# Two more pairs of projections as seven products of quarters, their weight sums made by accumulating transfers

### Which function is being tuned?

```python
p = jnp.einsum('bsd,de->bse', h, w_in[l])
c_val, c_gate, c_og, ts, r_og, g_conv, g_rwkv = jnp.split(p, SPLITS, axis=-1)
# _conv_branch
u = val * jax.nn.sigmoid(gate)
u = _causal_depthwise_conv(u, conv_k, conv_b)          # 31 taps
u = _layernorm(u, ln_g, ln_b, LN_EPS)
y_conv = (jax.nn.silu(u) * jax.nn.silu(og)) @ w_o
# _rwkv7_branch: token shift, scan over time per head, norm per head, then
y_rwkv = (o.reshape(bsz, seq, D_RWKV) * jax.nn.silu(og)) @ w_o
# joined
m = jax.nn.sigmoid(g_conv) * y_conv + jax.nn.sigmoid(g_rwkv) * y_rwkv
x = x + gate[:, None, :] * jnp.einsum('bsd,de->bse', m, w_out[l])
return _rmsnorm(x, final_g)
```

### What was edited?

`VAL` with `GATE` (pairs 1 to 7) and `OGP` with `ROG` (pairs 0 to 6) are computed in the same seven products as `GCP` with `GRP`. The three weight sums of each such pair of projections, and the sum that stands in the odd slot, are no longer made by VectorE: SyncE loads the pieces (three of 256 KB), and GpSimd issues four accumulating transfers of 256 KB, two from DRAM and two from SBUF. The sums of the value pair lie in the memory of `x`, which is stored to DRAM before the loop and loaded back in its last pair. Signs of the sums differ, so some gates come out negated, and the scale of their tanh is negated as well. The quarters are added up by VectorE into `vraw` and `oraw`, from where ScalarE and VectorE read them; the convolution's taps are cut differently around these sums, and `FILL` is shorter.

```diff
-FILL = (0, 12, 11, 12, 11, 13, 13)
-FILL_FIRST = (14, 9, 9, 10, 10, 10, 10)
+FILL = (0, 11, 11, 11, 11, 11, 11)
+FILL_FIRST = (13, 8, 9, 9, 9, 9, 9)
...
+        oraw = carve(4, P)
+        osum = [carve(512) for _ in range(2)] + [adaA[:, 2 * D + 512:]]
...
+        PAIR_OF = {"o": (OGP, ROG), "g": (GCP, GRP), "v": (VAL, GATE)}
+        vraw = view3(x[:, 1, 512:], P)
+        SUMS = {"o": osum, "g": bs, "v": [x[:, 0, 0:512], x[:, 0, 512:], x[:, 1, 0:512]]}
...
                 if w in (GCP, GRP) and q < LAST:
                     e.wait_ge(*dve.upto(f"bq11.{q}" if w == GCP else f"bq1221.{q}"))
+                elif w in (VAL, GATE) and q:
+                    e.wait_ge(*dve.upto(f"vq11.{q}" if w == VAL else f"vq1221.{q}"))
+                elif w in (OGP, ROG) and q < LAST:
+                    e.wait_ge(*dve.upto(f"oq11.{q}" if w == OGP else f"oq1221.{q}"))
...
+        def own_pair(e, what, q):
+
+            even, odd = PAIR_OF[what]
+            one, two = {"g": gate_banks_of, "o": output_banks_of, "v": value_banks_of}[what](q)
+            s2, s3, s4 = SUMS[what]
             low, high = hT[:, 0:4, :], hT[:, 4:8, :]
...
+            first, second = slot[even], slot[odd]
+            parts = ((one, 0, first[:, 0:512], low[:, :, tokens(0)]), (one, 1, first[:, 512:], high[:, :, tokens(0)]), (one, 2, s2, bt[1]),
+                     (two, 0, second[:, 0:512], bt[0]), (two, 1, s3, bt[2]), (two, 2, s4, high[:, :, tokens(1)]), (two, 3, second[:, 512:], bt[3]))
...
                 if n == 2:
                     e.wait_ge(*dve.upto("bt4"))
-                    e.wait_ge(*dve.upto(f"bs4.{q}"))
+                    e.wait_ge(*added[what][1].upto(f"sum2.{q}"))
                 if n == 3:
-                    read_out(e, PLACE[GRP, q] - 2)
+                    e.wait_ge(*added[what][0].upto(f"sum1.{q}"))
+                    read_out(e, PLACE[odd, q] - 2)
+                if n == 4:
+                    e.wait_ge(*added[what][2].upto(f"sum3.{q}"))
+                if n == 5:
+                    e.wait_ge(*added[what][3].upto(f"sum4.{q}"))
...
             if j < LAST:
-                for w in NEXT:
+                yield from own_pair(e, "v", j + 1)
+                for w in (K_, R_, V_):
                     yield from projection(e, w, j + 1)
-                for w in (OGP, ROG):
-                    yield from projection(e, w, j)
-                yield from own_gate_pair(e, j)
+                yield from own_pair(e, "o", j)
+                yield from own_pair(e, "g", j)
...
+            def first_value_sums(q):
+
+                e.wait_ge(*act.upto(f"vp1.{q}"))
+                e.tensor_tensor(vraw[:, 0:4:3, :], vraw[:, 1:2, :].to_broadcast([P, 2, P]), value_banks_of(q)[0][:, 1:3, :],
+                                ALU.add).then_inc(*dve.step(f"vq11.{q}"))
+
+            def other_value_sums(q):
+
+                two = value_banks_of(q)[1]
+                e.wait_ge(*pe.upto(f"p{GATE}.{q}"))
+                e.wait_ge(*dve.upto(f"vq11.{q}"))
+                e.tensor_tensor(vraw[:, 1:3, :], vraw[:, 3:4, :].to_broadcast([P, 2, P]), two[:, 0:2, :], ALU.add).then_inc(*dve.step(f"vu43.{q}"))
+                e.wait_ge(*dve.upto(f"vu43.{q}"))
+                e.tensor_tensor(vraw[:, 3, :], vraw[:, 2, :], two[:, 0, :], ALU.add).then_inc(*dve.step(f"vq22.{q}"))
+                e.wait_ge(*dve.upto(f"vq22.{q}"))
+                e.tensor_tensor(vraw[:, 1:3, :], vraw[:, 1:3, :], two[:, 2:4, :], ALU.add).then_inc(*dve.step(f"vq1221.{q}"))
...
             if more:
-                slice_sum(0)
                 dve_decays(e, j + 1)
...
+        def slice_additions(e, what, j):
+
+            even, odd = PAIR_OF[what]
+            s2, s3, s4 = SUMS[what]
+            from_odd = a["w_rwkv"][j * NR + odd, :, :]
+            s1 = slot[odd][:, 0:512]
+            e.wait_ge(*in_slot[odd].upto(f"rw{odd}.{j}"))
+            e.dma_start(s1, from_odd[:, 512:], accum_op=ALU.add).then_inc(*added[what][0].step(f"sum1.{j}"))
+            e.wait_ge(*in_sum[what][1].upto(f"a11.{j}"))
+            e.dma_start(s3, from_odd[:, 0:512], accum_op=ALU.add).then_inc(*added[what][2].step(f"sum3.{j}"))
+
+        def later_additions(e, what, j):
+
+            even, odd = PAIR_OF[what]
+            s2, s3, s4 = SUMS[what]
+            s1 = slot[odd][:, 0:512]
+            e.wait_ge(*in_sum[what][0].upto(f"a11.{j}"))
+            e.wait_ge(*added[what][0].upto(f"sum1.{j}"))
+            e.dma_start(s2, s1, accum_op=ALU.add).then_inc(*added[what][1].step(f"sum2.{j}"))
+
+        def last_additions(e, what, j):
+
+            s2, s3, s4 = SUMS[what]
+            e.wait_ge(*in_sum[what][2].upto(f"a12.{j}"))
+            e.wait_ge(*added[what][1].upto(f"sum2.{j}"))
+            e.dma_start(s4, s2, accum_op=ALU.add).then_inc(*added[what][3].step(f"sum4.{j}"))
+
         def pool_rwkv(e, j):
 
+            if j == 0:
+                for additions in (slice_additions, later_additions, last_additions):
+                    additions(e, "v", 1)
             e.wait_ge(*act.upto(f"N.{j}"))
...
             e.tensor_tensor(Zs[j % 2], Nt, each(cst2_of("first")), ALU.mult).then_inc(*pool.step(f"Z0.{j}"))
+            if j < LAST:
+                for additions in (slice_additions, later_additions, last_additions):
+                    for what in "og":
+                        additions(e, what, j)
+            if j < LAST - 1:
+                for additions in (slice_additions, later_additions, last_additions):
+                    additions(e, "v", j + 2)
             e.wait_ge(*dve.upto(f"taps.{j}"))
...
+            def load_sums(what, j):
+                if j == (what == "v"):
+                    e.wait_ge(*pe.upto("lora"))
+                even, (s2, s3, s4) = PAIR_OF[what][0], SUMS[what]
+                src = a["w_rwkv"][j * NR + even, :, :]
+                e.dma_start(s2, src[:, 0:512]).then_inc(*in_sum[what][0].step(f"a11.{j}"))
+                e.dma_start(s3, src[:, 0:512]).then_inc(*in_sum[what][1].step(f"a11.{j}"))
+                e.dma_start(s4, src[:, 512:]).then_inc(*in_sum[what][2].step(f"a12.{j}"))
...
+                e.dma_start(x_dram.ap()[t * P:(t + 1) * P, :], x[:, t, :]).then_inc(*to_x.step(f"x.{t}"))
+            load_projection(VAL, 1)
+            load_projection(GATE, 1)
+            e.wait_ge(*to_x.upto("x.1"))
+            load_sums("v", 1)
```

More of the change, by code:

```diff
@@ L166, in build @@
         in_ada = [tally(f"loads_into_ada{n}", 16) for n in range(2)]
+        in_sum = {w: [tally(f"loads_into_sum{n}_{w}", 16) for n in range(3)] for w in "ogv"}
+        added = {w: [tally(f"additions_into_sum{n}_{w}", 16) for n in range(4)] for w in "ogv"}
+        to_x = tally("stores_to_x", 16)
         to_g = tally("stores_to_g", 16)
@@ L1033, in gate_banks_of, with output_banks_of, value_banks_of @@
             return [view3(bank[PLACE[w, q] % 2][:, :], P) for w in (GCP, GRP)]
-        def own_gate_pair(e, q):
-            one, two = gate_banks_of(q)
+        def output_banks_of(q):
+            return [view3(bank[PLACE[w, q] % 2][:, :], P) for w in (OGP, ROG)]
+        def value_banks_of(q):
+            return [view3(bank[PLACE[w, q] % 2][:, :], P) for w in (VAL, GATE)]
+        def own_pair(e, what, q):
+            even, odd = PAIR_OF[what]
+            one, two = {"g": gate_banks_of, "o": output_banks_of, "v": value_banks_of}[what](q)
+            s2, s3, s4 = SUMS[what]
             low, high = hT[:, 0:4, :], hT[:, 4:8, :]
-            first, second = (slot[w] for w in (GCP, GRP))
-            parts = ((one, 0, first[:, 0:512], low[:, :, tokens(0)]), (one, 1, first[:, 512:], high[:, :, tokens(0)]), (one, 2, bs[0], bt[1]),
-                     (two, 0, second[:, 0:512], bt[0]), (two, 1, bs[1], bt[2]), (two, 2, bs[2], high[:, :, tokens(1)]), (two, 3, second[:, 512:], bt[3]))
+            first, second = slot[even], slot[odd]
+            parts = ((one, 0, first[:, 0:512], low[:, :, tokens(0)]), (one, 1, first[:, 512:], high[:, :, tokens(0)]), (one, 2, s2, bt[1]),
+                     (two, 0, second[:, 0:512], bt[0]), (two, 1, s3, bt[2]), (two, 2, s4, high[:, :, tokens(1)]), (two, 3, second[:, 512:], bt[3]))
             for n, (out, at, w, rhs) in enumerate(parts):
                 if n == 0:
-                    e.wait_ge(*in_slot[GCP].upto(f"rw{GCP}.{q}"))
-                    read_out(e, PLACE[GCP, q] - 2)
+                    e.wait_ge(*in_slot[even].upto(f"rw{even}.{q}"))
+                    read_out(e, PLACE[even, q] - 2)
                 if n == 2:
                     e.wait_ge(*dve.upto("bt4"))
-                    e.wait_ge(*dve.upto(f"bs4.{q}"))
+                    e.wait_ge(*added[what][1].upto(f"sum2.{q}"))
                 if n == 3:
-                    read_out(e, PLACE[GRP, q] - 2)
+                    e.wait_ge(*added[what][0].upto(f"sum1.{q}"))
[4 more added lines that the diff above has]
+                    e.wait_ge(*added[what][3].upto(f"sum4.{q}"))
                 for k in range(4):
@@ L1053, in own_gate_pair @@
```

(121 more changed lines are left out.)

24 lines of the change are left out of this document (13 added, 11 removed).

### Where does the old version spend its time?

How to read it: one execution, slowest core, us unless ns; L and a number is a source line. 1 busy time by engine, 2 the same in 40 slices (tenths; PEclk the granted TensorE clock), 3 DMA queues, 4 the chain that set the end, 5 groups by cost and what they waited for, 6 DMA issues and landing times.

```text
span 1050.2 us, 22114 instructions
## 1 busy us (share of the span) xinstructions
PE 1038.9 (99%) x9080; PEld 904.0 (86%) x9080; DVE 777.4 (74%) x1738; ACT 251.3 (24%) x674; POOL 127.2 (12%) x174
## 2 busy tenths in 40 slices
PE   9999999999999999999999999999999999999997
PEld 8899999999988599999645988898898989887983
DVE  4599898888743477777657788767878778777875
ACT  4142333314300110010001432323223232324101
POOL 1000000000055211100250010010100001010052
PEclk9999999999999999999999999999999999999999
DMA  8797475733377356565455333333333322161261
GB/s 270 239 342 228 161 254 193 229 139 122 130 240 231 140 82 241 196 196 175 183 198 203 101 101 102 101 102 101 105 103 97 121 82 81 42 242 42 82 161 40
DMA packets 72310, 162.71 MB, mean 155 GB/s; under 512 B 18929, under 2 KB 33169, under 8 KB 72210
## 3 DMA queue, kind: packets, MB, share of 16 engines
q1 hardware_dynamic: 71202, 159.67, 46.2%
q10 hardware_dynamic: 1008, 1.63, 0.5%
HBM read 160.17 MB, written 1.11 MB: 154 GB/s over the span
## 4 chain that ended last, share of the span: by engine, by line
PE 95%; DVE 3%; DMA 1%; issue 0%; ACT 0%; POOL 0%; DVEq 0%; ACTq 0%; POOLq 0%
PE bank L866 28%; PE bank L1026 18%; PE bank L497 11%; PE bank L937 6%; PE bank L1052 4%; PE bank L871 2%; PE bank L798 2%; PE bank L841 2%; PE bank L1198 2%; PE bank L1210 2%; PE bank L1367 2%; PE bank L1089 1%; PE bank L999 1%; PE bank L1005 1%; PE bank L575 1%; PE bank L528 1%
## 5 line engine op out<-in xcount | busy, mean ns | idle before, releaser
L1026 PE MATMUL bank<-hT,slots 128*128 128x256 f32 x896 | 204.9, 382 | 0.0
L1026 PEld LDWEIGHTS bank<-hT,slots 128*128 128x128 f32 x896 | 167.6, 190 | 23.3 <-issue 0.3
L866 PE MATMUL bank<-hT,slots 128*128 128x128 f32 x896 | 111.3, 276 | 0.5 <-DVE arena L2045 0.5
L866 PEld LDWEIGHTS bank<-hT,slots 128*128 128x128 f32 x896 | 105.4, 192 | 1.4 <-issue 1.4
L2541 DVE SCALAR_TENSOR_TENSOR arena<-padA,par,arena 128x256 f32<-128x256 f32 x232 | 102.8, 504 | 0.0
L866 PE MATMUL bank<-arena,slots 128*128 128x128 f32 x768 | 95.6, 275 | 0.0
L866 PEld LDWEIGHTS bank<-arena,slots 128*128 128x128 f32 x768 | 90.9, 192 | 0.5
L497 PE MATMUL bank<-arena,slots 128*128 128x256 f32 x304 | 66.2, 379 | 0.0
L497 PEld LDWEIGHTS bank<-arena,slots 128*128 128x128 f32 x304 | 57.6, 190 | 8.2 <-DMA slots<-in_w_br 0.4
L937 PE MATMUL bank<-slots,arena 128*128 128x512 f32 x128 | 55.4, 592 | 0.0
L866 PE MATMUL bank<-x,slots 128*128 128x128 f32 x416 | 55.0, 275 | 0.0
(11 more groups left out here) (486 smaller groups left out, 1941.8 us busy)
## 6 DMA issues: line engine op xcount, KB each, us to landing
slots<-in_w_rwkv SPq DMA_DIRECT2D x72, 512.0 KB, 3.6
slots<-in_w_heads SPq DMA_DIRECT2D x64, 512.0 KB, 4.5
slots<-in_w_gu SPq DMA_DIRECT2D x44, 512.0 KB, 4.5
arena<-in_ada_w SPq DMA_DIRECT2D x24, 512.0 KB, 5.2
slots<-in_w_down SPq DMA_DIRECT2D x20, 512.0 KB, 4.4
slots<-in_w_br SPq DMA_DIRECT2D x32, 256.0 KB, 2.9
slots<-in_w_out SPq DMA_DIRECT2D x16, 512.0 KB, 4.5
slots<-in_w_y SPq DMA_DIRECT2D x16, 512.0 KB, 6.7
```

What stands on the lines that cost most here:

```text
L866: end = e.matmul(out, w[:, k * P:(k + 1) * P], rhs[:, k, :], start=k == 0, stop=k == 3)
L1026: end = e.matmul(proj(w, q), slot[w][:, k * P:(k + 1) * P], hT[:, k, :], start=k == 0, stop=k == KT - 1)
```

### How fast was the old version?

| | before |
|---|---|
| median of three runs | 1052.84 us (1052.25 to 1053.37) |
| profiled execution | 1051.98 us, span 1050.2 us |
| TensorE busy | 1038.9 us (99%) |
| VectorE busy | 777.4 us (74%) |
| ScalarE busy | 251.3 us (24%) |
| GpSimd busy | 127.2 us (12%) |
| queue q1 (all weight loads) | 159.67 MB, 46.2% of 16 engines |
| plain projections, line 1026 | 896 records, 204.9 us busy |
| seven products of GCP and GRP, line 1052 | 392 records |

### Faster or slower?

Change in run time: +0.9%.

| | before | after |
|---|---|---|
| median | 1052.55 us (four runs, 1051.35 to 1053.37) | 1062.41 us (four runs, 1058.93 to 1064.42) |
| ratio after to before | | 1.009, 95% interval 1.0068 to 1.0112 |
| profiled execution | 1051.98 us, span 1050.2 us | 1061.58 us, span 1059.8 us |
| TensorE busy | 1038.9 us | 1035.4 us |
| GpSimd busy | 127.2 us | 200.7 us |

TensorE is busy for 3.5 us less and the program ends 9.6 us later. A mark that every pair leaves tells where: the start of GpSimd's first operation of the pair (line 3082 before, 3183 after), in us of the span.

The account below looks back on a forecast made before the run. TensorE was taken to bound the pair loop; 14 x 0.41 = 5.7 us off 1052.8 gives 1047.1 us, and with 0.7 us allowed for waits 1047.8 us, range 1045.8 to 1055.0.

Parts of the forecast that it names:

- The saving: Pair loop, TensorE: two plain projections take 7.07 us, seven quarter products 6.67 us, so 0.41 us less per pair of projections.
- The sum: Output gates of pairs 0 to 6, value and gate of pairs 1 to 7: 14 x 0.41 = 5.7 us off the end.
- VectorE's work about even: Pair loop: VectorE loses four 128x512 sums per pair and gets eight smaller ones, about even, with 7 us slack in 40.
- The tightest place: Value pair of pair 1, starting about 600 us, loads from near 588; 0.7 us allowed for waits there and at bank-freeing sums.
- The transfers: Pair loop: added loads and additions raise the transfers' share from 0.33 to about 0.71, or 0.93 if an addition costs double.
- The strongest way to slower: Additions several times slower than loads, each pair's third sum late: 1.5 us wait in seven pairs, about 1057.6 us.
- The slower side: Whole kernel: the outcome that the change makes it slower, given a chance of 0.19.

### Why was the prediction wrong?

The prediction was 1047.8 us, 5 us faster; the kernel took 1062.4 us, 9.9 us more than the 1052.55 us before.

**The main cause.** The change lets the first value pair, at 600 us, be computed in seven products, and from the third on these need sums that did not exist yet. The sums of the input's quarters, which VectorE makes last in its opening list, ended at 606.6 us; the weight sum, two chained accumulating transfers behind two loads, landed at 607.1 us. TensorE stood still for 5.3 us and then ran at its lower clock for a stretch: 5.5 + 2.8 = 8.3 us against a kernel without either wait. From there to the last pair the marks of the pairs (GpSimd's first operation in each) lay 1.4 us further apart in total, where a shortening of about 5 us was forecast; that part is the second cause, below. Shown by runs: with the additions of this pair left out the kernel still took 1061.97 us; with the input sums made early and nothing else changed, 1063.49 us; with both waits gone and the value sums moved on VectorE, 1048.1 us, against 1055.8 us for the same kernel with the input sums late.

**The saving: 0.41 us of TensorE for each pair of projections.** Right. With TensorE's wait in each pair taken away, the marks of pairs 3 to 7 came 45.7 to 46.0 us after one another in place of 46.6, that is about 0.8 us less for two projection pairs of 0.41 us each.

**The sum: fourteen such pairs take 5.7 us off TensorE, and so off the end.** This step failed inside the loop. The work went (TensorE 3.5 us less busy over the span, at a lower clock in one stretch), but in pairs 1 to 6 TensorE waited 0.9 us for a copy of VectorE, and a pair took as long as before or a little longer (from the mark of pair 2 on 46.65 to 46.90 us against 46.6). VectorE's list is worked off in order: the three sums of the value pair stood before the decay step and the taps, VectorE idled 1.96 us for TensorE's last product of the pair, and everything behind came late. With the sums moved behind the decay step and three taps that wait was gone, and the kernel went from 1061.97 to 1055.8 us (both without the first value pair's additions). In pair 0 another wait of 1.0 or 1.1 us for VectorE (line 2642) stood in the changed kernel and in every variant of it, also in the one of 1048.1 us; there pair 0 took 39.6 us against 39.0 before, and why is open. So that 1048.1 us is near the forecast 1047.8 us does not show every term of the forecast right.

**VectorE's work about even, with 7 us of slack in 40.** The busy share was right (30 to 33 us in 40 before, 30 to 31 after). Reading it as slack was wrong: idle time elsewhere in the pair does not help a sum that has to wait for one product and is itself ahead of a copy in the chain.

**The tightest place: the first value pair, at about 600 us, with 0.7 us of wait allowed there and at the banks.** This is the step that failed most. The place and its time were right (599.98 us), the size was not: 8.3 us. I counted the loads and the additions only. By the prediction's own figures a load from 588 and two additions at 3.6 us or more gave about 599 us or later, with 602 us needed, and that left no room for the 6.1 and 6.9 us that the two took beside other loads (with those held back they took under 5.1 and 3.9 us). And the input sums were not counted at all, though the timeline of VectorE before has them:

```profile
603.83 0.68 DVE L2272 TENSOR_TENSOR slots<-hT 128x512 f32<-128x512 f32 x1
...
605.74 0.69 DVE L2277 TENSOR_TENSOR slots<-hT,slots 128x512 f32<-128x512 f32 x1
```

Before, their first reader was the gate pair, which began at 635.6 us, so their end at 606.4 us cost nothing; the change moved the first reader to 602 us. The wait `bt4` stands in the changed function itself. That TensorE would come back at half speed was not in the sum either: it made 5.5 us of idle time into 8.3. The Trainium skill, "TensorE: Matmul & The Clock Gate", Part 1, section "What's actually happening", says that "the default state is throttled, and activity releases the throttle"; the trace agrees, with a mean granted clock of 0.61 and 0.71 in the two stretches from 605 to 615 us, in which the idle time ends and the products go on, and 1.00 in the stretches before and after.

**The transfers: 0.71 of their capacity, or 0.93 if an addition costs double.** It did cost double (2.1% against 1.07% of the engines' time per MB), and the share was 0.83 to 0.87 in the loop.

**The strongest way to slower: the third sum late in every pair.** This did not happen. In pairs 1 to 6 no wait of TensorE is put down to a transfer, and with all additions left out the pairs did not get shorter (46.9 us) and the kernel took 1062.5 us. The slower side had another way in.

What stays open: a complete kernel without the first wait. The 1048.1 us were measured without the four additions of one pair. To compute that one pair plainly, or to start it later, was not tried. Nor was a kernel with all additions, the input sums early, the value sums moved and the other loads held back: with the loads held back the second sum landed at 604.3 us at the latest, where the third product could have begun at about 602.1 us, so my estimate is that up to 2 us of the wait would be left, and the clock after it is open.

### What carries over to other kernels?

When work is moved to a form that needs prepared operands, list everything that each first use waits for, and compare with the trace when each is ready: an operand that was early for its old reader may be late for the new one. The profile puts a wait on several things down to the last; removing that one may show the next, so look when the others ended before pricing it. An engine with a quarter of its time idle can still hold another one, if an operation that must wait stands in its list ahead of one in the chain: put independent work before it.

### What did the runs show of the hardware?

An idle stretch cost TensorE more than itself. Behind 5.3 us of idle time, work that took 4.1 us at full clock took 6.9 us, 2.8 us more, with the granted clock at its lower level (1.2 GHz) for a part of it. With the input sums made early and nothing else changed the idle time was 3.5 us, and the same work took 7.0 us without a further wait of 0.2 us, so the shorter wait did not lower that price.

A GpSimd operation seems to slow a VectorE operation beside it. VectorE's `TENSOR_SCALAR` of line 2568 (128x256) took 0.41 or 0.42 us in five of six pairs of the kernel after (0.50 in the sixth), where GpSimd was still at its additions, and 0.69 us in each of the six pairs without additions, where GpSimd's operation ran at the same time. In the kernel before, without additions as well, it took 0.70 us in six of eight pairs. The timeline of the kernel without additions:

```profile
763.54 0.84 POOL L3190 TENSOR_TENSOR arena<-arena 128x256 f32<-128x256 f32 x1 [11.74 <-DVE arena L2577]
763.84 0.69 DVE L2568 TENSOR_SCALAR arena<-padA,par 128x256 f32<-128x256 f32 x1
```

This lies ahead of the copy for which TensorE waits, and that wait is 1.1 us a pair there against 0.9 us after; so the additions, by keeping GpSimd busy, seem to have helped there. It is argued from these numbers, not tried by itself, and it does not explain all: of the pairs of the kernel after, three took 46.65 us but two 46.9 us, one of these with the short form of the operation. In that one TensorE was busy for 45.96 us in place of 45.74 us, and why is open. The Trainium skill, "SBUF — State Buffer", section "Who interferes with whom", says that VectorE in one of its two-port modes and GpSimd share a pair of ports, and that whichever begins first keeps it for its whole instruction. The trace agrees in direction, with the 0.28 us by which the operation was longer; in which mode it ran no run shows.
